# Two token blocks projected side by side at the start, and the gates of each later block split in two, in an eight-core decoder layer

**Profiler page.** The page is one execution under the profiler, slowest core; times in us unless marked ns, Lnnn a source line. Parts: engine busy times, 40 slices in busy tenths (PEclk is TensorE's granted clock), DMA queues, the critical chain, the costliest instruction groups (busy, mean ns, idle before and its releaser), DMA issues.

```text
span 971.7 us, 23497 instructions; the slowest of 8 cores (956.5 to 971.7 us)
## 1 busy us (share of the span) xinstructions
PE 792.5 (82%) x7456; PEld 426.1 (44%) x7456; DVE 647.4 (67%) x782; ACT 628.0 (65%) x950; POOL 355.8 (37%) x266
## 2 busy tenths in 40 slices
PE   1966898998989999999986677776667776797997
PEld 1422334443434434334444455554455555543443
DVE  2663394885948779395855589897668997832333
ACT  3761676667666776775869988889998987700000
POOL 3542154472734737255644632223440111100000
PEclk9977999999989999999999888888899998998999
DMA  9999556373644727327248896541865567089898
GB/s 179 159 196 161 142 120 156 77 163 93 141 115 98 180 60 162 105 62 161 79 143 222 148 226 167 150 120 47 207 213 143 120 159 199 3 246 309 283 291 257
DMA packets 175175, 152.03 MB, mean 156 GB/s; under 512 B 108112, under 2 KB 152144, under 8 KB 174544
## 3 DMA queue, kind: packets, MB, share of 16 engines
q1 hardware_dynamic: 142816, 110.64, 47.8%
q0 software_dynamic: 16208, 13.11, 8.5%
q10 hardware_dynamic: 16032, 26.78, 8.3%
HBM read 103.81 MB, written 48.23 MB: 156 GB/s over the span
## 4 chain that ended last, share of the span: by engine, by line
PE 44%; ACT 16%; issue 15%; DMA 12%; DVE 8%; POOL 1%; ACTq 1%; SPq 1%; DVEq 1%; POOLq 0%
PE pj_ps L252 17%; ACT Pb L852 9%; PE ol_ps L779 5%; PE st_ps L1097 5%; PE ol_ps L1097 5%; DMA w<-w_in 4%; DMA GTs<-g 4%; PE pj_ps L272 3%; PE st_ps L718 3%; PE rot_ps L264 2%; DMA mt<-MTs 2%; DVE tb L419 2%; ACT Rt L861 2%; PE ms_ps L260 2%; DVE acc L895 1%
## 5 line engine op out<-in xcount | busy, mean ns | idle before, releaser
L252 PE MATMUL pj_ps<-xsT,w 128*128 128x512 bf16 x1344 | 313.0, 388 | 13.4 <-DVE vst L434 8.8
L852 ACT ACTIVATE Pb<-st_ps 128x1024 bf16<-128x1024 f32 (+1 forms) x236 | 225.3, 1010 | 34.8 <-PE st_ps L718 34.0
L481 POOL TENSOR_TENSOR tc<-ta,tb 128x512 f32<-128x512 f32 x104 | 136.4, 1315 | 215.3 <-DVE tb L419 215.3
L779 PE MATMUL ol_ps<-Pb,V 128*64 128x128 bf16 (+1 forms) x1616 | 148.1, 246 | 74.0 <-DVE M L914 27.8
L252 PEld LDWEIGHTS pj_ps<-xsT,w 128*128 128x128 bf16 x1344 | 131.1, 99 | 176.5 <-issue 32.3
L411 DVE SCALAR_TENSOR_TENSOR ta<-pj_ps,gv,cosb 128x512 f32<-128x512 f32 x104 | 77.0, 740 | 115.9 <-ACT qc L329 113.9
L779 PE MATMUL ol_ps<-Pb,ones_sb 128*64 128x128 bf16 (+1 forms) x1616 | 144.7, 241 | 0.7 <-issue 0.7
L779 PEld LDWEIGHTS ol_ps<-Pb,V 128*64 128x64 bf16 x1616 | 94.5, 116 | 110.9 <-issue 105.3
L884 DVE TENSOR_TENSOR Pb<-Pb,mask_b 128x1024 bf16<-128x1024 bf16 (+1 forms) x172 | 119.0, 720 | 31.4 <-ACT Pb L852 30.8
L426 DVE TENSOR_TENSOR o<-tc,rinv 128x512 bf16<-128x512 f32 x104 | 132.1, 1282 | 8.1 <-DMA QTs<-o 8.1
L718 PE MATMUL st_ps<-Qc,Kc 64*128 64x128 bf16 (+1 forms) x1616 | 104.6, 244 | 22.1 <-ACT Pb L852 19.7
(11 more groups left out here) (51 smaller groups left out, 887.7 us busy)
## 6 DMA issues: line engine op xcount, KB each, us to landing
x<-x SPq DMA_DIRECT2D x128, 128.0 KB, 5.7
out<-acc ACTq DMA_DIRECT2D x128, 128.0 KB, 5.4
xt<-x SPq DMA_DIRECT2D x120, 128.0 KB, 3.7
QTs<-o SPq DMA_DIRECT2D x64, 128.0 KB, 3.9
GTs<-g ACTq DMA_DIRECT2D x64, 128.0 KB, 4.0
Qc<-QTs SPq DMA_DIRECT2D x16, 512.0 KB, 7.3
Gc<-GTs SPq DMA_DIRECT2D x16, 512.0 KB, 5.8
w<-w_in POOLq DMA_DIRECT2D x13, 512.0 KB, 28.7
```

The lines of the kernel that those rows point to most:

```text
L252: i = e.matmul(pj(g)[:], lhsT=w16[:, dc, col:col + 128], rhs=xsT[n % 2][:, dc, :], start=(dc == 0), stop=(dc == 7))
L481: e.tensor_tensor(out=tc[cs][:], in0=ta[cs][:], in1=tb[cs][:], op=ALU.add).then_inc(s_tc, 1)
L779: i = e.matmul(at(ol[p, t, :]), lhsT=ones_sb[:] if t else v[h], rhs=pb[:, h, col:col + width], start=begin, stop=J.last and col + width == ...
L852: e.activation(out=Pb[k % NP][:, :, J.col0:], in_=st_ps[k % 2][:, :, J.col0:], func=AF.Exp).then_inc(s_exp, 1)
```

**Timings so far.**

| | before |
|---|---|
| time, median of 3 runs | 982.78 us (973.04 to 1003.85) |
| the profiled execution's own time | 973.38 us |
| its span, slowest core | 971.7 us |
| spans of the 8 cores | 956.5 to 971.7 us |
| PE busy | 792.5 us (82%) |
| VectorE (DVE) busy | 647.4 us (67%) |
| ScalarE (ACT) busy | 628.0 us (65%) |
| GpSimd (POOL) busy | 355.8 us (37%) |
| mean granted TensorE clock, slowest core | 0.943 |

**Computes.**

```python
def reference(x, norm_gain, w_in, q_norm_a, k_norm_a, sinks_a, q_norm_b, k_norm_b, w_out):
    ...
        hdn = rmsnorm(x, norm_gain[i])
        proj = jnp.einsum("bsd,de->bse", hdn, w_in[i])
        q_a, k_a, v_a, g_a, q_b, k_b, v_b, g_b = jnp.split(proj, split_at, axis=-1)

        q_a = rope(rmsnorm(q_a.reshape(b, S, A_HEADS, HEAD_DIM), q_norm_a[i]), pos)
        k_a = rope(rmsnorm(k_a.reshape(b, S, A_KV_HEADS, HEAD_DIM), k_norm_a[i]), pos)
        ...
        o_a = o_a.reshape(b, S, A_WIDTH).astype(x.dtype) * jax.nn.silu(g_a)
        ...
        o_b = o_b.reshape(b, S, B_WIDTH).astype(x.dtype) * jax.nn.silu(g_b)
        mixed = jnp.concatenate([o_a, o_b], axis=-1)
        x = x + jnp.einsum("bse,ed->bsd", mixed, w_out[i])
```

**Change tried.** The order of the groups is made by a function. Blocks 0 and 1 are interleaved: both use a set of weight columns before the next is wanted, and the gates of these blocks come in pairs. Block 1 is transposed by TensorE, in four groups of the kind "turn", whose results ScalarE and VectorE copy to SBUF. Each later block has gates 0 to 3 behind its seventh chunk and gates 4 to 7 behind va. At a gate, each engine finishes all the chunks that it has left (`chunks_beside`); DMA stores do so only at the last gates. The transposed x has 3 buffers in place of 2, the v tiles 4 in place of 2, and va's tile 2 in place of 1. The weights come in another order.

```diff
-WCOLS = [512, 0, 1792, 256, 1280, 2048, 1536, 2304, 2560, 768, 1024, 2816, 3072]
+WCOLS = [512, 0, 1792, 256, 768, 1280, 1024, 2304, 2560, 2048, 2816, 1536, 3072]
...
-GROUPS = []
-for _n in range(NTB):
-    for _i in range(NQK):
-        GROUPS.append((_n, "qk", _i))
-        if _n and _i in V_AFTER:
-            GROUPS.append((_n, "vb", V_AFTER[_i]))
-    if _n == 0:
-        GROUPS += [(_n, "vb", _j) for _j in range(4)]
-    GROUPS.append((_n, "va", 0))
-    GROUPS += [(_n, "gate", _i) for _i in range(8)]
-NG = len(GROUPS) // NTB
+def make_groups():
+    groups = []
+    add = lambda n, kind, *which: groups.extend((n, kind, i) for i in which)
+    add(0, "qk", 0, 1, 2)
+    for j in range(4):
+        add(0, "qk", 3 + j)
+        if j == 3:
+            add(0, "gate", 0, 1)
+        add(1, "turn", j)
+    add(1, "qk", 0, 1, 2)
+    add(1, "gate", 0, 1)
+    add(1, "qk", 3, 4)
+    add(0, "qk", 7)
+    add(1, "qk", 5, 6)
+    add(0, "qk", 8)
+    add(1, "qk", 7, 8)
+    for n in range(2):
+        add(n, "gate", 2, 3)
+    for i in range(2):
+        add(i, "va", 0)
+        add(0, "vb", 2 * i)
+        add(0, "qk", 9 + i)
+        add(0, "vb", 2 * i + 1)
+        add(1, "qk", 9 + i)
+    for n in range(2):
+        add(n, "gate", 4, 5)
+    for i in range(2):
+        add(1, "vb", 2 * i)
+        add(0, "qk", 11 + i)
+        add(1, "vb", 2 * i + 1)
+        add(1, "qk", 11 + i)
+    for n in range(2):
+        add(n, "gate", 6, 7)
+    for n in range(2, NTB):
+        for i in range(NQK):
+            add(n, "qk", i)
+            if i in V_AFTER:
+                add(n, "vb", V_AFTER[i])
+            if i == 6:
+                add(n, "gate", 0, 1, 2, 3)
+        add(n, "va", 0)
+        add(n, "gate", 4, 5, 6, 7)
+    return groups
...
+def chunks_beside(lag, all_gates):
+    beside, left = [], []
+    for n, kind, i in GROUPS:
+        now = []
+        if kind == "qk":
+            left.append(CHAIN[n, i])
+            now = left[:-lag]
+        elif kind == "gate" and (all_gates or (n, i) in LAST_GATES):
+            now = left
+        left = left[len(now):]
+        beside.append(now)
+    return beside
...
-NXT, NCH, NSO, NSG, NPJ, NKP = 4, 5, 6, 4, 4, 2
+NXT, NXB, NCH, NSO, NSG, NVS, NPJ, NKP = 4, 3, 5, 6, 4, 4, 4, 2
...
     def scalar(e):
...
+        beside = chunks_beside(2, True)
         for g, (n, kind, i) in enumerate(GROUPS):
+            if kind == "qk" and i == 0 and 1 < n < NTB - 1:
+                rms(4 * (n + 1), 4 * (n + 2))
+            for k in beside[g]:
+                inverse_norm(k)
             if kind == "qk":
...
                 square_and_copy(n, g, i)
+                p = position(n, i)
+                if n < 2 and p in (2, 3, 4, 6):
+                    x = 4 + (2, 3, 4, 6).index(p)
+                    squares(x)
+                    rms(x, x + 1)
+                if n < 2 and 16 <= p < 20:
+                    squares(8 + p - 16)
+                if n < 2 and p == 20:
+                    rms(8, 12)
+            elif kind == "turn" and i % 2:
+                keep_second(g, i)
             elif kind == "gate":
...
+                x = GATED[n, i]
+                gate(g, x)
+                if x:
+                    store_gate(x - 1)
+                if n < 2 and i >= 6:
+                    squares(12 + 2 * n + i - 6)
+                elif 1 < n < NTB - 2 and i >= 4:
                     squares(4 * (n + 2) + i - 4)
...
     def sync(e, load_first_pair):
...
+        for k in range(4, 8):
+            e.wait_ge(d_w[k - 3], 16)
+            load_x(k)
```

More of the change, by code:

```diff
@@ new lines @@
+GROUPS = make_groups()
+NG = len(GROUPS)
+of_kind = lambda kind: [(_n, _i) for _n, _kind, _i in GROUPS if _kind == kind]
+CHUNKS, VTILES, GATES = of_kind("qk"), of_kind("vb"), of_kind("gate")
+CHAIN, VTILE, GATED = ({_x: _k for _k, _x in enumerate(_list)} for _list in (CHUNKS, VTILES, GATES))
+TURNED = {_i: _g for _g, (_n, _kind, _i) in enumerate(GROUPS) if _kind == "turn"}
+GEND = [1 + max(_g for _g in range(NG) if GROUPS[_g][0] == _n) for _n in range(NTB)]
+FIRST_CHUNK = [0, 0] + [_n * NQK for _n in range(2, NTB)]
@@ new lines @@
+LAST_GATES = [(0, 6)] + [(_n, 4) for _n in range(2, NTB)]
+LAST_CHUNKS = [2 * NQK - 1] + [(_n + 1) * NQK - 1 for _n in range(2, NTB)]
+def chunks_beside(lag, all_gates):
[10 more added lines that the diff above has]
+    return beside
@@ L152, in projection_buffers @@
         junk16=sb("junk16", [128, D], BF16), ss=sb("ss", [128, 32], F32), rstd=sb("rstd", [128, 32], F32),
-        xsT=[sb(f"xsT{i}", [128, 8, TB], BF16) for i in range(2)],
+        xsT=[sb(f"xsT{i}", [128, 8, TB], BF16) for i in range(NXB)],
         cosb=[sb(f"cosb{i}", [128, TB], F32) for i in range(2)], sinb=[sb(f"sinb{i}", [128, TB], F32) for i in range(2)],
@@ L161, in projection_buffers @@
         g16=[sb(f"g16_{i}", [128, TB], BF16) for i in range(NSG)],
-        vst=[sb(f"vst{i}", [128, 4, 128], BF16) for i in range(2)], vast=sb("vast", [128, 4, 128], BF16),
+        vst=[sb(f"vst{i}", [128, 4, 128], BF16) for i in range(NVS)], vast=[sb(f"vast{i}", [128, 4, 128], BF16) for i in range(2)],
         tr_ps=tr_ps, pj_ps=[ps(f"pj_ps{i}", [128, TB]) for i in range(NPJ)],
@@ L185, in project @@
     s_g16, s_vb, s_va = sem("s_g16"), sem("s_vb"), sem("s_va")
[L187 to L192, removed]
+    s_tr, s_x0, s_x1v, s_x1s = sem("s_tr"), sem("s_x0"), sem("s_x1v"), sem("s_x1s")
+    is_q = lambda k: QK[CHUNKS[k][1]][2] == "q"
+    position = lambda n, i: CHAIN[n, i] - FIRST_CHUNK[n]
     qs_of_slot = lambda k: sum(is_q(x) for x in range(k % NSO, k + 1, NSO))
@@ L210, in wait_pj_free @@
         if kind == "qk":
-            e.wait_ge(s_ta, chain(n, i) + 1)
+            e.wait_ge(s_ta, CHAIN[n, i] + 1)
         elif kind == "vb":
-            e.wait_ge(s_vb, n * 4 + i + 1)
+            e.wait_ge(s_vb, VTILE[n, i] + 1)
         elif kind == "va":
             e.wait_ge(s_va, n + 1)
+        elif kind == "turn":
+            e.wait_ge(s_x1s if i % 2 else s_x1v, i // 2 + 1)
         else:
-            e.wait_ge(s_g16, n * 8 + i + 1)
+            e.wait_ge(s_g16, GATED[n, i] + 1)
     def pj(g):
@@ L224, in wait_xsT, with wait_turned @@
             e.wait_ge(s_x0, 4)
-        else:
-            e.wait_ge(d_xsT[n % 2], 64 * ((n + 1) // 2))
+        elif n == 1:
+            e.wait_ge(s_x1v, 2)
+            e.wait_ge(s_x1s, 2)
+        else:
+            wait_turned(e, n)
+    def wait_turned(e, n):
+        e.wait_ge(d_xsT[n % NXB], 64 * len(range(n, 1, -NXB)))
     def load_x_tile(e, k):
@@ L240, in stored @@
             e.wait_ge(d_g16[s], 16 * len(range(s, n * 8, NSG)))
+        for s in range(NVS):
+            e.wait_ge(d_vst[s], 16 * len(range(s, n * 4, NVS)))
         for s in range(2):
-            e.wait_ge(d_vst[s], 16 * 2 * n)
-        e.wait_ge(d_vast, 16 * n)
+            e.wait_ge(d_vast[s], 16 * len(range(s, n, 2)))
     def tensor(e):
@@ L279, in project_va, with turn_x @@
                 for dc in range(8):
-                    i = e.matmul(pj(g)[:, 128 * j:128 * j + 128], lhsT=xsT[n % 2][:, dc, j * 128:(j + 1) * 128],
+                    i = e.matmul(pj(g)[:, 128 * j:128 * j + 128], lhsT=xsT[n % NXB][:, dc, j * 128:(j + 1) * 128],
                                  rhs=w16[:, dc, C_VA:C_VA + 128], start=(dc == 0), stop=(dc == 7))
+            i.then_inc(s_pj, 1)
+        def turn_x(g, j):
+            wait_pj_free(e, g)
+            e.wait_ge(s_xs16, 4 + j + 1)
+            for c in range(8):
+                i = e.transpose(out=tr_ps[g % NPJ][:, c, :], in_=xs16[j][:, c * 128:(c + 1) * 128], identity=ident_sb[:])
             i.then_inc(s_pj, 1)
@@ L296, in tensor @@
                 project_va(n, g)
+            elif kind == "turn":
+                turn_x(g, i)
             else:
@@ L340, in inverse_norm, with gate, store_gate @@
             e.activation(out=rinv[cs][:], in_=rinv[cs][:], func=AF.Exp, scale=-0.5,
-                         bias=(-math.log(8.0) if QK[i][2] == "q" else 0.0)).then_inc(s_rinv, 1)
-        def gate(n, g, gi):
-            s = gi % NSG
+                         bias=(-math.log(8.0) if is_q(k) else 0.0)).then_inc(s_rinv, 1)
+        def gate(g, x):
+            s = x % NSG
             e.wait_ge(s_pj, g + 1)
-            if n * 8 + gi >= NSG:
-                e.wait_ge(d_g16[s], 16 * ((n * 8 + gi) // NSG))
+            if x >= NSG:
+                e.wait_ge(d_g16[s], 16 * (x // NSG))
             e.activation(out=g16[s][:], in_=pj(g)[:], func=AF.Silu).then_inc(s_g16, 1)
[L350 to L353, removed]
+        def store_gate(x):
+            n, gi = GATES[x]
+            e.wait_ge(s_g16, x + 1)
+            e.dma_start(out=T["GTs"][gi][:, n * TB:(n + 1) * TB], in_=g16[x % NSG][:]).then_inc(d_g16[x % NSG], 16)
         def keep_turned(j):
@@ L367, in scalar @@
             keep_turned(j)
+        beside = chunks_beside(2, True)
         for g, (n, kind, i) in enumerate(GROUPS):
+            if kind == "qk" and i == 0 and 1 < n < NTB - 1:
```

(83 more changed lines are left out.)

59 lines of the change are left out of this document (30 added, 29 removed).

**Outcome.** Faster: a run takes 0.83% less time than it did.

The kernel takes 969.26 us (median of 17 runs, 964.84 to 1026.32) against 980.65 us before in the same rounds. The ratio is 0.9917, 95% interval 0.9896 to 0.9938, so it is 0.8% faster, about 8 us. (The ranges contain executions in which one die ran at a lower clock; every ratio here leaves such executions out.)

The account below looks back on a forecast made before the run. The prediction took TensorE to be tied, through the order of groups, to whatever feeds or drains its banks. Savings of 18 us in blocks 0 and 1 and 3 us later, 21 off about 978, gave 956 us, range 934 to 976.

Parts of the forecast that it names:

- The pair of first blocks: Blocks 0 and 1, interleaved to run on the weights already there: 125 us for both, 18 us less than 143.2.
- Block 0's surplus of 25 us: Block 0 takes 84.1 us, block 1 59.1; late weights and a matmul clock of 0.88 were to explain the difference.
- Block 1's tiles of x: At the start, loads of block 1's x tiles also queue behind weights; no separate size given within the 125 us estimate.
- Table loads: ScalarE's 1.28 us loads around gate batches: some 8 us more in blocks 0 and 1, 2.6 us per later block.
- The later blocks: Six later blocks: VectorE catches up in mid-block, table loads and fewer covering gates nearly cancel it; 0.5 us gained each, 3 in all.
- Attention and output untouched: The kernel's attention and output parts were to stay as they were, adding nothing to the 21 us saved.

**Why the prediction was right or wrong.**

The forecast was 956 us, 22 us less. The time fell by 8 us, the right way but by less than half. Both terms of the sum were wrong, in opposite directions.

- **The pair of first blocks, forecast 18 us shorter: wrong, and the main cause of the outcome.** The sum gave the four transpositions of block 1 some 2 us and no wait. TensorE waits 15 to 21 us ahead of them, its granted clock is 0.78 up to 60 us on the slowest core, and block 2 begins at 171.7 us instead of 164.8 (median of the cores). More than half of what was missed comes from the order of the programs: each transposition stands directly behind a chunk, while VectorE scales its input only behind its own work for that same chunk. With the scaling moved ahead of that work and nothing else, block 2 began at 158.5 us and the kernel took 0.9767 of the time before. With block 1 computed from block 0's tiles, so that its data was in place from the start, but in the old order, it began at 166.3 us, and waits of 4.06 and 4.19 us stood where 4.07 and 4.19 had been. With both edits it began at 155.2 us. The forecast meant 146.8 us, so 8.4 of the 24.9 us missed were removed by no run; 3.9 to 4.2 us of them are a wait for ScalarE's copy of the last transposition, and the cause of the rest stays open.
- **"Block 0's surplus of 25 us comes from weights that arrive late": wrong in its larger wait.** The 8.41 us ahead of the later gates was put down to weights, but the trace names VectorE's copy of a v tile there. In a kernel with four v buffers and the old order this wait was gone, with the weights loaded in the same order. With two v buffers and only the last gate's store moved it was still 6.22 us. So VectorE had waited for the store that empties one of the two v buffers. Nothing was won by its going: block 1 then waited 5 to 12 us for its transposed x, and block 2 began at 161.7 us with two v buffers as with four. The start is held by several supplies one behind the other, and taking one wait away uncovers the next.
- **Block 1's tiles of x "come behind weights, too": right, but no price was put on it.** Taking those loads away was worth 5.4 us with the order as it was and 3.3 us with the scaling early.
- **Table loads, put at 8 us for the pair and 2.6 us for each later block: the amount was right, its effect mostly not.** ScalarE makes 18 more loads of 1.28 us ahead of attention, 23 us against the 24 foreseen. But it had slack: the later blocks became shorter with 2.8 us more work on it, and the early scaling won 13 us in the pair with every load in place. One wait does hang on them in part: ScalarE's copy of the last transposition stands behind such a load, and TensorE waits 3.9 to 4.2 us for it. The Trainium skill, "ScalarE: Activation LUTs", section "What ACT_TABLE_LOAD costs", gives 1283 ns for the load and another 1380 ns of drain for each switch. The trace agrees with the first (1.28 us) and not with the second: the activation ahead ends 0.02 us before the load, and the next one starts 1.29 us after the load's start.
- **The later blocks, forecast 0.5 us shorter each, 3 us in all: wrong.** Blocks 3 to 5 went from 57.5 to 54.5 us, and all six gave 13 us. The forecast weighed only the split of the gates. Put on top of the rest, the split is worth 0.9 us a block (55.4 to 54.5). It takes away about 2.2 us of waits for VectorE in mid-block, as forecast, and leaves TensorE's stall at the block's end 0.6 us longer than it would be with eight gates there (1.66 against 1.06 us). The other 2.1 us come from a line of the diff that was not priced: the last gate's store is no longer issued directly behind its SiLU. That one edit in the kernel before gave blocks of 55.4 us and a ratio of 0.9889. It takes a wait of 0.56 us off ScalarE, TensorE's stall at the block's end falls from 1.66 us or more to mostly 1.06 to 1.2, and the clock falls behind 2 of 32 block ends where it fell behind 23. Each such fall had cost 1.7 us. The two shares hold for this order of adding them; the split with the store in its old place was not run.
- **Attention and output untouched: right** to 2.4 us (464.2 and 461.8 us).

Added up by ratio: the store's move takes 1.1% off (0.9889, interval 0.9780 to 0.9997), the split and what comes with it on top 1.0% (0.9785 together, 0.9747 to 0.9822), and the pair puts 1.3% back.

**What to carry to other kernels.**

When work for one engine is placed directly behind a group, look where in the *supplying* engine's program its input is made: if that is behind the same group's follow-up, the consumer waits for its own product to go around. Price every moved instruction of a diff, a store that waits for its own engine's result among them. Here 0.56 us on the engine that feeds TensorE at a block's end was worth 2 us. And price a late supply at the start of a kernel by what it would uncover, since the next one may be due just as late.

**What the runs showed of the hardware.**

The clock's answer to a stall is not fixed by the stall. With eight gate buffers in the kernel before, idle times of 1.66 and 1.75 us on one core were followed once by full clock and once by a chunk at about half (3.40 against 1.89 us). At 32 block ends of that kernel the stalls had a median of 1.66 us, and the clock fell behind 18 of them. At 32 block ends of the kernel after they had the same median, and it fell behind 8. With the last gate's store moved in the kernel before, the median was 1.08 us, and the clock fell behind 2 (stalls of 2.09 and 2.39 us) and held behind one of 1.66. So a block's time came in two sizes 1.7 us apart, and shortening the stall by 0.6 us moved most blocks to the shorter one. The Trainium skill, "TensorE: Matmul & The Clock Gate", section "What's actually happening", has the clock at 1.2 or 2.4 GHz and nothing between. The trace agrees with two levels: a chunk's eight matmuls take 1.89 us or, wholly at the lower level, 3.57, and the values between (2.82 us on core 0 of the kernel after, at 46.10 us, and the 3.40 us above) are chunks in which the clock changes.
